# Memory keys, filters and first projections in one stage with an order written out; the tokens of an expert chosen from two halves

### What is the reference?

```python
mem_n = rms_norm(mem, mem_norm_g)                 # 256 x 1024
u = rms_norm(x, mix_norm_g[0])                    # 1024 x 1024
proj = u @ hy_w_in[0]                             # 1024 x 2560
main_in, cq = proj[..., :3 * D_MAIN], proj[..., 3 * D_MAIN:]
k_taps = hyena_filters(T, w1, b1, w2, b2, w3, freq)
k_fft = jnp.fft.rfft(k_taps, axis=0)
mk, mv = jnp.split(mem_n @ w_kv, 2, axis=-1)      # both layers' w_mem_kv
...
# hyena_filters
h = jnp.sin(fr * (feats @ w1 + b1))               # 1024 x 64
h = jnp.sin(fr * (h @ w2 + b2))
h = (h @ w3).reshape(L, 2, 2, 768) * jnp.exp(-t * abs(deltas))
h = h / (jnp.sum(jnp.abs(h), axis=(0, 2), keepdims=True) + 1e-6)
...
# hyena_mixer, first step: a convolution over three tokens of the 2304 main columns
uc = sum(up[:, j:j + T] * short_w[j] for j in range(3))
...
# expert_choice_ffn: each of 16 experts takes its 128 best tokens
aff = jax.nn.softmax(xn @ w_router, axis=-1)
g, idx = lax.top_k(jnp.swapaxes(aff, 1, 2), 128)
```

### What does the change do?

`phase_mem`, `phase_filters` and `phase_hy_in` become one stage, `phase_front`. Its tiles are smaller: weights come in blocks of 128 columns, filter taps in six units `u` of 256 columns with eight blocks `t` each, and the filter tile `SD` holds one unit. The taps' product now takes split operands (`hS` holds the high part of the layer's output on 64 partitions and its low part on the other 64). The low part of every weight block is made on GpSimd. `front_schedule` writes out the order of small steps that every engine follows: 12 steps of the projections (an output of 128 columns is four steps `hy`), then 78 pairs of one step of projections, turns of `mem` or memory keys and values (`turn`, `kv`) with one step of the filters (`build`, `even`, `odd`, `sums`). A `hy` step is 12 matmuls of 512 columns.

In `phase_moe` the affinities lie on 32 partitions, an expert's first 512 tokens on one and its last 512 on another, `top_tokens` runs on 32 x 512 and finds the best 128 of each half, and the two lists are merged: a matmul with a reversed identity (`back`, loaded at the start of the stage) turns the second list round, and the larger of each pair is taken.

```diff
-def phase_mem(K, mem, g, w_kv, mkD, mvD):
...
-def phase_hy_in(K, x, g, w_in, short_w, ucD, cqD):
...
-def phase_filters(K, w1, b1, w2, b2, w3, freq, featT, decay, cosF, sinF, KD, inv):
...
+def front_schedule():
+    first = [("hy", f, half, part) for f in range(20) for half in range(2) for part in range(2)]
+    first += [("turn", 8), ("turn", 9)] + [("kv", b) for b in range(8)]
+    second = []
+    for u in range(6):
+        second += [("build", u, t) for t in range(8)]
+        second += [("even", u, 0), ("odd", u, 0), ("sums", u), ("even", u, 1), ("odd", u, 1)]
+    lead = len(first) - len(second)
+    steps = first[:lead]
+    for a, b in zip(first[lead:], second):
+        steps += [a, b]
+    return steps
...
+def phase_front(K, x, g, w_in, short_w, mem, mem_g, w_kv, filt, featT, decay, cosF, sinF, ucD, cqD, KD, mkD, mvD, inv):
...
+    W = Weights(P, [wview(w_in)[:, :, c * 128:c * 128 + 128] for c in range(20)]
+                + [wview(w_kv[b // 4])[:, :, b % 4 * 128:b % 4 * 128 + 128] for b in range(8)], 8, 128,
+                lambda b: mm.at(2 * b + 2 if b < 20 else 21 + b), nraw=2)
+    even, odd = (ps[:, i:i + 2, :].rearrange("p b (j n) -> p (b j) n", j=2) for i in (4, 6))
...
+    def build_mm(e, u, t):
+        i = 9 * u + t
+        e.wait_ge(*w3_lo.at(u + 1))
+        if i == 0:
+            e.wait_ge(*h_lo.at(1))
+        if i >= 2:
+            e.wait_ge(*b_ev.at(i - 1))
+        h = hS[:, t * 128:(t + 1) * 128]
+        e.matmul(ps[:, 2 + i % 2, :], h, w3p.hi, start=True, stop=False)
+        e.matmul(ps[:, 2 + i % 2, :], h, w3p.lo, start=False, stop=True).then_inc(*b_mm.inc())
+    def build_v(e, u, t):
+        n, i = 8 * u + t, 9 * u + t
+        f = fr[n % 3]
+        e.wait_ge(*b_mm.at(i + 1))
+        e.wait_ge(*d_in[n % 4].landed(n // 4 + 1))
+        if n >= 3:
+            e.wait_ge(*f_acc.at(n - 2))
+        e.tensor_tensor(f[:], ps[:, 2 + i % 2, :].rearrange("p (d n) -> p d n", d=2),
+                        dr[n % 4][:].unsqueeze(1).to_broadcast([128, 2, 256]), ALU.mult).then_inc(*b_ev.inc())
+        if t == 0:
+            e.wait_ge(*(sp_odd.at(2 * u) if u else h_lo.at(1)))
+        e.wait_ge(*b_ev.now())
+        e.tensor_tensor(SD[:, 0, t, :], f[:, 0, :], f[:, 1, :], ALU.add)
+        e.tensor_tensor(SD[:, 1, t, :], f[:, 0, :], f[:, 1, :], ALU.subtract).then_inc(*f_sum.inc())
+    def build_a(e, u, t):
+        n = 8 * u + t
+        e.wait_ge(*f_sum.at(n + 1))
+        e.activation(fr[n % 3][:], fr[n % 3][:], ACT.Abs).then_inc(*f_abs.inc())
+        if t == 7:
+            e.activation(neg[:], SD[:, :, 6:8, :], ACT.Copy, scale=-1.0).then_inc(*n_neg.inc())
+    def build_g(e, u, t):
+        n = 8 * u + t
+        f, a = fr[n % 3], acc[u % 2]
+        e.wait_ge(*f_abs.at(n + 1))
+        if t == 0:
+            if u >= 2:
+                e.wait_ge(*b_mm.at(9 * (u - 2) + 9))
+            e.tensor_tensor(a[:], f[:, 0, :], f[:, 1, :], ALU.add).then_inc(*f_acc.inc())
+        else:
+            e.wait_ge(*f_acc.now())
+            e.tensor_tensor(a[:], a[:], f[:, 0, :], ALU.add).then_inc(*P.pool.inc())
+            e.wait_ge(*P.pool.now())
+            e.tensor_tensor(a[:], a[:], f[:, 1, :], ALU.add).then_inc(*f_acc.inc())
...
+    def hy_mm(e, f, half, part):
+        i, w = 2 * f + half, W.block(f)
+        if part == 0:
+            if half == 0:
+                e.wait_ge(*W.w_lo.at(f + 1))
+            if f == 0:
+                e.wait_ge(*u_lo.at(8 * half + 8))
+                e.wait_ge(*l_arg.at(2))
+            if i >= 2:
+                e.wait_ge(*ev.at(i - 1))
+        for k in range(4 * part, 4 * part + 4):
+            m = mm3(e, ps[:, i % 2, :], w[:, k, :], uT[:, k, half * 512:half * 512 + 512], k == 0, k == 7)
+        if part == 1:
+            m.then_inc(*mm.inc())
...
+    def hy_a(e, f, half):
+        i = 2 * f + half
+        e.wait_ge(*mm.at(i + 1))
+        if half == 0:
+            raw_free(e, f)
+        e.activation(raw[f % 2][:, half * 512:half * 512 + 512], ps[:, i % 2, :], ACT.Copy).then_inc(*ev.inc())
+        if half == 0:
+            W.hi(e, f + 1)
...
+    def kv_mm(e, b):
+        i, w = 40 + b, W.block(20 + b)
+        e.wait_ge(*W.w_lo.at(21 + b))
+        e.wait_ge(*ev.at(i - 1))
+        if b == 0:
+            e.wait_ge(*u_lo.at(20))
+        for t in range(1 if b % 4 < 2 else 2):
+            for k in range(8):
+                if b % 4 < 2:
+                    m = mm3(e, ps[:, i % 2, 0:256], w[:, k, :], uT[:, k, 0:256], k == 0, k == 7)
+                else:
+                    m = mm3(e, ps[:, i % 2, t * 128:(t + 1) * 128], uT[:, k, t * 128:(t + 1) * 128], w[:, k, :], k == 0, k == 7)
+        m.then_inc(*mm.inc())
+    def kv_a(e, b):
+        i, f = 40 + b, 20 + b
+        e.wait_ge(*mm.at(i + 1))
+        raw_free(e, f)
+        e.activation(raw[f % 2][:, 0:256], ps[:, i % 2, 0:256], ACT.Copy).then_inc(*ev.inc())
+        W.hi(e, f + 1)
...
+        layer_v(e, 0)
+        for t in range(3):
+            scale(e, t)
+        turn_lo(e, 0)
+        layer_v(e, 1)
+        for t in range(3, 8):
+            scale(e, t)
+            turn_lo(e, t - 2)
+        h_split_lo(e)
+        turn_lo(e, 6)
+        turn_lo(e, 7)
+        scale(e, 8)
+        scale(e, 9)
+        for s in schedule:
+            if s[0] == "hy" and s[2:] == (1, 1):
+                hy_v(e, s[1])
...
+        w3_split_lo(e, 0)
+        W.lo(e, 0)
+        for s in schedule:
+            if s[0] == "hy" and s[3] == 1:
+                if s[2] == 0:
+                    W.lo(e, s[1] + 1)
+                else:
+                    hy_out(e, s[1])
+            elif s[0] == "build":
+                build_g(e, *s[1:])
+            elif s[0] == "even" and s[2] == 0:
+                w3_split_lo(e, s[1] + 1)
+            elif s[0] == "odd":
+                odd_out(e, 2 * s[1] + s[2])
+            elif s[0] == "kv":
+                W.lo(e, 21 + s[1])
+                kv_store(e, s[1])
     P.run(sync, tensor, vector, scalar, gpsimd)
...
-        for t4 in range(2):
-            for j in range(4):
-                m = e.transpose(ps[0:16, 5 + t4, j * 128:(j + 1) * 128], lg[:, t4 * 4 + j, :], ident[:])
-            m.then_inc(*af_t.inc())
+        for j in range(4):
+            m = e.transpose(ps[0:32, 5, j * 128:(j + 1) * 128], aff[:, j, :], ident[:])
+        m.then_inc(*af_t.inc())
...
-        e.transpose(ps[:, 2, 0:16], idf[:], ident[0:16, 0:16]).then_inc(*tk_t.inc())
-        e.transpose(ps[:, 3, 0:16], val[:], ident[0:16, 0:16]).then_inc(*tk_t.inc())
+        e.transpose(ps[:, 2, 0:32], val[:], ident[0:32, 0:32]).then_inc(*tk_t.inc())
+        e.transpose(ps[:, 3, 0:32], idf[:], ident[0:32, 0:32]).then_inc(*tk_t.inc())
+        e.wait_ge(*tk_b.at(2))
+        e.matmul(ps[:, 4, 0:32], back[:], best[:, 0:2, :].rearrange("p a n -> p (a n)"), start=True, stop=True
+                 ).then_inc(*tk_j.inc())
...
-            e.tensor_copy(affT[:, t4 * 512:t4 * 512 + 512], ps[0:16, 5 + t4, :]).then_inc(*af_v.inc())
+        e.tensor_tensor(aff[:].rearrange("p j (h n) -> p h j n", h=2), lg[:].rearrange("p (h j) n -> p h j n", h=2),
+                        bc(sm[:, 2, :].rearrange("p (h j) -> p h j", h=2), [128, 2, 4, 16]), ALU.mult).then_inc(*s_aff.inc())
+        e.wait_ge(*af_t.at(1))
+        e.tensor_copy(half[:], ps[0:32, 5, :]).then_inc(*af_v.inc())
         e.wait_ge(*af_v.now())
         top_tokens(e)
         e.wait_ge(*tk_t.at(1))
...
-        e.tensor_copy(tok[:], ps[:, 2, 0:16]).then_inc(*tok_v.inc())
+        e.tensor_copy(best[:, 0, :], ps[:, 2, 16:32]).then_inc(*tk_b.inc())
+        e.tensor_copy(best[:, 2, :], ps[:, 2, 0:16]).then_inc(*tk_d.inc())
         e.wait_ge(*tk_t.at(2))
-        e.tensor_copy(gat[:], ps[:, 3, 0:16]).then_inc(*gat_v.inc())
+        e.tensor_scalar(best[:, 1, :], ps[:, 3, 16:32], 512.0, None, ALU.add).then_inc(*tk_b.inc())
+        e.tensor_copy(best[:, 3, :], ps[:, 3, 0:16]).then_inc(*tk_d.inc())
+        e.wait_ge(*tk_j.at(1))
+        e.wait_ge(*tk_d.now())
+        e.tensor_tensor(best[:, 4, :], best[:, 2, :], ps[:, 4, 0:16], ALU.is_ge).then_inc(*tk_d.inc())
+        e.tensor_tensor(best[:, 5, :], best[:, 3, :], ps[:, 4, 16:32], ALU.subtract).then_inc(*tk_d.inc())
+        e.wait_ge(*tk_d.now())
+        e.tensor_tensor(best[:, 5, :], best[:, 5, :], best[:, 4, :], ALU.mult).then_inc(*tk_d.inc())
+        e.wait_ge(*tk_d.now())
+        e.tensor_tensor(tok[:], best[:, 5, :], ps[:, 4, 16:32], ALU.add).then_inc(*tok_v.inc())
+        e.tensor_tensor(gat[:], best[:, 2, :], ps[:, 4, 0:16], ALU.max).then_inc(*gat_v.inc())
         tokens_lo(e, 0)
         for x in range(16):
```

More of the change, by code:

```diff
@@ L603, in spectrum_mm @@
[L603 to L619 removed]
+        for n in range(4):
+            load_decay(e, n)
@@ L627, in spectrum_mm, with even_a @@
-        m.then_inc(*sp_odd.inc())
-    def spectrum_x(e, s):
+        m.then_inc(*(sp_even if part == "even" else sp_odd).inc())
+    def even_a(e, s):
         e.wait_ge(*sp_even.at(s + 1))
@@ new lines, in tensor @@
```

(93 more changed lines are left out.)

451 lines of the change are left out of this document (259 added, 192 removed).

### What did one profiled run look like?

How to read it: one execution, slowest core, us unless ns; L and a number is a source line. 1 busy time by engine, 2 the same in 40 slices (tenths; PEclk the granted TensorE clock), 3 DMA queues, 4 the chain that set the end, 5 groups by cost and what they waited for, 6 DMA issues and landing times. The chain is left out here.

```text
span 5004.6 us, 50264 instructions
## 1 busy us (share of the span) xinstructions
PE 3773.9 (75%) x19398; PEld 3173.7 (63%) x19398; DVE 3057.6 (61%) x4272; ACT 1858.0 (37%) x2528; POOL 865.0 (17%) x508
## 2 busy tenths in 40 slices
PE   5869967473999694886757998596767899945677
PEld 3657756353888693675546888474555898733456
DVE  5543289726877636998557778433874106578844
ACT  2112111312766512665315677243543222222222
POOL 2302222011111001000011111120202332233311
PEclk7879988786999896999878999798888999977789
DMA  3132132243999711001346999411013422134351
GB/s 101 69 116 84 59 135 76 56 164 138 343 345 350 271 64 58 8 10 32 110 162 233 359 349 338 124 66 34 17 43 126 128 82 100 65 112 135 110 174 53
DMA packets 344293, 675.45 MB, mean 135 GB/s; under 512 B 60151, under 2 KB 193783, under 8 KB 338872
## 3 DMA queue, kind: packets, MB, share of 16 engines
q1 hardware_dynamic: 314728, 563.43, 32.9%
q0 software_dynamic: 29328, 108.81, 6.5%
...
## 5 line engine op out<-in xcount | busy, mean ns | idle before, releaser
L1440 DVE TENSOR_TENSOR w_lo<-w_raw,w_hi 128x1536 fp32r<-128x1536 f32 (+1 forms) x344 | 643.0, 1903 | 201.5 <-ACT w_hi L1434 200.4
L1434 ACT ACTIVATE w_hi<-w_raw 128x1536 fp32r<-128x1536 f32 (+1 forms) x352 | 564.0, 1606 | 273.3 <-DMA w_raw<-in_exp_w_down 118.5
L185 PE MATMUL ps<-uT_hi,w_hi 128*128 128x512 f32 (+1 forms) x976 | 387.2, 397 | 24.2 <-POOL w_lo L370 18.1
L186 PE MATMUL ps<-uT_lo,w_hi 128*128 128x512 f32 (+1 forms) x976 | 385.1, 395 | 0.0
L187 PE MATMUL ps<-uT_hi,w_lo 128*128 128x512 f32 (+1 forms) x976 | 384.9, 394 | 0.0
L185 PE MATMUL ps<-w_hi,xT_hi 128*128 128x384 f32 x1024 | 350.7, 342 | 21.1 <-DVE xT_lo L1570 15.2
L187 PE MATMUL ps<-w_hi,xT_lo 128*128 128x384 f32 x1024 | 344.3, 336 | 0.0
L186 PE MATMUL ps<-w_lo,xT_hi 128*128 128x384 f32 x1024 | 343.6, 336 | 0.0
L185 PE MATMUL ps<-w_hi,y_hi 128*128 128x512 f32 x640 | 252.7, 395 | 80.8 <-DVE w_lo L370 80.8
L185 PE MATMUL ps<-w_hi,uT_hi 128*128 128x256 f32 x992 | 280.6, 283 | 22.5 <-POOL w_lo L370 15.8
L186 PE MATMUL ps<-w_lo,uT_hi 128*128 128x256 f32 x992 | 280.3, 283 | 0.0
...
## 6 DMA issues: line engine op xcount, KB each, us to landing
w_raw<-in_exp_w_gate SPq DMA_DIRECT2D x128, 768.0 KB, 8.6
w_raw<-in_exp_w_up SPq DMA_DIRECT2D x128, 768.0 KB, 6.0
...
y_raw<-yD SPq DMA_DIRECT2D x24, 512.0 KB, 8.7
```

Of the source, the lines that this page charges most:

```text
L185: e.matmul(out, a.hi, b.hi, start=start, stop=False)
L186: e.matmul(out, a.hi, b.lo, start=False, stop=False)
L1434: e.activation(wsp[n % NSPLIT].hi[:, 0:w], raw[n % NRAW][:, 0:w], ACT.Copy).then_inc(*w_hi.inc())
L1440: e.tensor_tensor(o.lo[:, 0:w], raw[n % NRAW][:, 0:w], o.hi[:, 0:w].bitcast(F32), ALU.subtract).then_inc(*done.inc())
```

### How long did it take before?

| what | us |
|---|---|
| median of three runs (5000.52 to 5006.85) | 5001.9 |
| the profiled execution | 5006.42 |
| its span, from the first to the last instruction | 5004.6 |
| PE busy | 3773.9 (75%) |
| DVE busy | 3057.6 (61%) |
| ACT busy | 1858.0 (37%) |
| POOL busy | 865.0 (17%) |

### Did it help?

Faster: a run takes 2.6% less time than it did.

The changed kernel takes 4869.82 us (median of 4, 4868.95 to 4877.77) beside 5001.21 for the kernel before: a ratio of 0.9742, interval 0.973 to 0.9754, 131 us less. The forecast was 4856, with a range of 4800 to 4925. Its profiled execution is the 4877.77; that is 128.6 less than the one of before, where the sum said 150. The forecast was set against that execution, which is 5 above the median of the kernel before.

A forecast was written before the change was run, and what follows sets the result against it. PE was taken to bound 400-odd us of the front and to wait for short chains in some 220, and to idle during the choice of tokens. 5006.4 - 100 (front) - 50 (choice) = 4856 us, range 4800 to 4925.

The forecast's parts named there:

- the sum: Whole kernel: 100 us less in the front and 50 in the choice of tokens, 5006.4 to 4856.
- The choice: Choice of tokens in the expert stages: shorter passes over half the columns, -25 us in each of two layers, -50.
- the merge: Choice of tokens: joining the two lists adds seven small passes and a trip to PE, 1.8 us.
- start, to the first projection: Front: PE's first projection waits for both filter layers and eight turned tiles, until 58 us; bounds 52 and 70.
- PE's work at full clock: Front: projections, spectra, builds, turns and sums, keys and values; 406 us, including 3 for first outputs at low clock.
- turns: Front: the turns ahead of the memory keys and values have a chain of their own, 4 us.
- keys and values, waits: Front, memory keys and values: each next block's split takes longer than PE's filter step covers, 15 us uncovered.
- builds, waits: Front, filter taps: DVE and GpSimd passes wait for each other, plus lag at unit ends, 22 us; bounds 5 and 45.
- clock, with the 3 of the first products: Front: 10 us lost to PE's granted clock, bounds 0 and 40, besides 3 for the first outputs.
- end: End of the front: last butterflies 3.0 us and a store of 5 to 6, 9 together.
- front: The new stage's end: 524 us against 624.5, so -100; low bounds give 479, high ones 596.
- The rival that VectorE and GpSimd become the bound: Front, while taps are built: a period takes 16.5 us instead of 13.1, total 4905; chance 0.15.

The follow-up runs named there:

- its own run: Three old front stages kept, only the choice of tokens from two halves, against the kernel before: 4949.17 us beside 4994.82, ratio 0.991.
- The splits made ahead: Changed kernel with a third pair of tiles for split weights, each split made two outputs ahead: 4831.56 us, ratio 0.9672 to the kernel before.
- The run with 256 columns: Changed kernel with value blocks multiplied like key blocks, in products of 256 columns, w_lo waits kept: 4839.44 us, ratio 0.9695 to the kernel before.

### Why was the prediction right, and where its sum was off?

The choice was -50 by the sum: 48 by the trace, 45.6 by its own run. A pass fell by 1.216 - 0.682 = 0.53 us, as two other passes' slope had said; the merge is 1.6 (reckoned 1.8).

The front, term by term:

| term | sum | after |
|---|---|---|
| start, to the first projection | 58 | 51.2 |
| wait of the second output for its split | none | 4.7 |
| PE's work at full clock | 403 | 408 |
| turns | 4 | 4.8 |
| keys and values, waits | 15 | 13.2 |
| builds, waits | 22 | 14.3 |
| clock, with the 3 of the first products | 13 | 34.5 |
| end | 9 | 7.5 |
| front | 524 | 538.25 |

The 408 is reckoned from the pitches, and the 34.5 is the remainder of the other rows; the granted clock by itself gives the 33 told above. **The start** was over-sized: the layer's first product ran at 9.7 (sum 12.5), its first argument was there at about 20 (sum 22.9), and shorter waits for ScalarE came between. The wait of the second output was missed: a chain as in the keys, which I had looked for only there. **Work** was 5 too small because 192 products of 128 columns cost 0.111 each and not 0.083; the pitch of 0.06 in the earlier trace rows was one step in a row of products whose weight loads come every 0.117, and I took it for a price. (the earlier trace rows are 22.49 apart, not 22.46, which changes nothing.) **Keys and values** and the **turns** were right in place and size. **Builds**: the place was right, also the units (0 and 4 most, 4.16 each), the size 8 too large. The rival that VectorE and GpSimd become the bound did not come: from 240 to 300 PE is 98% busy though passes of 0.42 last up to 2.10.

The step that was off is **the clock**: 13 with the first products was taken from shares of busy time, with 43 as its upper bound, and 34 it was. A share was the wrong measure. The projections, which were reckoned at risk as pairs, kept the full clock where no wait was near; the loss sits in or just behind most waits (about 2 to 3 us each) and, some 18 of it, in the two stretches of the value blocks from 459.3 and from 500.3. The Trainium skill, "TensorE: Matmul & The Clock Gate", section "HAM oscillation — how this bites in real kernels", blames the waits between groups of products. The splits made ahead agree (21 us back with 18 of waits). The run with 256 columns shows that the waits alone do not make it here: they stayed, and the value blocks ran at 0.91 and not 0.50.

The total came within 14 us because a faster start and shorter waits hid part of the clock's cost; that was luck. What stays open: why the clock falls behind the wait that ends at 457.64 and not behind the equal one that ends at 450.66, and why products of 128 columns did not get it back; the runs show only which changes prevent it.
